# Eight modulation strips computed by GpSimd and ScalarE, and weight strips stored in 16 KB pieces

**Profile.** How to read it: one execution, slowest core, us unless ns; L and a number is a source line. 1 busy time by engine, 2 the same in 40 slices (tenths; PEclk the granted TensorE clock), 3 DMA queues, 4 the chain that set the end, 5 groups by cost and what they waited for, 6 DMA issues and landing times.

```text
span 1157.6 us, 24513 instructions
## 1 busy us (share of the span) xinstructions
PE 994.5 (86%) x9646; PEld 673.4 (58%) x9647; DVE 403.1 (35%) x847; ACT 338.3 (29%) x760; POOL 218.2 (19%) x330
## 2 busy tenths in 40 slices
PE   4799999999799878999998669999999869986581
PEld 2577776656555745666766357887555636654340
DVE  1533331089533611222222373223753622221114
ACT  3532232189521201111111453224752111111011
POOL 0000000000000143344443102900000233432221
PEclk9999999989899999999999779999999888998886
DMA  9997857480502959999999676225437789999983
GB/s 339 343 386 263 279 186 273 169 294 1 219 19 95 351 203 403 421 423 424 421 424 403 228 244 156 73 73 182 183 116 301 281 347 420 423 424 422 425 366 117
DMA packets 92967, 321.76 MB, mean 278 GB/s; under 512 B 21289, under 2 KB 33234, under 8 KB 80610
## 3 DMA queue, kind: packets, MB, share of 16 engines
q1 hardware_dynamic: 85026, 305.00, 68.4%
q0 software_dynamic: 7008, 12.62, 2.9%
q10 hardware_dynamic: 864, 3.15, 0.7%
HBM read 313.28 MB, written 13.99 MB: 283 GB/s over the span
## 4 chain that ended last, share of the span: by engine, by line
PE 67%; DMA 20%; DVE 6%; issue 4%; ACT 2%; SPq 1%; POOL 1%; POOLq 0%; DVEq 0%; ACTq 0%
PE ps L2006 21%; PE ps L1782 20%; DMA expert_sets<-in_moe_w_up_dram 12%; PE ps L1928 7%; PE ps L1666 5%; DMA kT<-in_ada_w_dram 3%; PE ps L1689 3%; PE ps L1833 2%; PE ps L1813 2%; DMA ring<-in_ada_w_dram 2%; PE ps L1855 1%; PE ps L1884 1%; DMA expert_rows<-moe,scatter_idx 1%; PE ps L1718 1%; DMA moe<-h_rows,gather_idx 1%
## 5 line engine op out<-in xcount | busy, mean ns | idle before, releaser
L2006 PE MATMUL ps<-expert_sets,moe 128*32 128x256 f32 x6304 | 369.5, 396 | 78.6 <-DMA expert_sets<-in_moe_w_up_dram 37.6
L2006 PEld LDWEIGHTS ps<-expert_sets,moe 128*32 128x32 f32 x6304 | 246.8, 114 | 200.6 <-issue 98.6
L1593 DVE STREAM_TRANSPOSE moe<-moe 128x256 f32<-128x256 f32 x70 | 45.8, 654 | 309.0 <-PE ps L2006 282.8
L1782 PE MATMUL ps<-w_high,x_high 128*128 128x512 f32 x352 | 142.3, 404 | 7.1 <-DVE x_low L509 5.4
L1782 PE MATMUL ps<-w_high,x_low 128*128 128x512 f32 x352 | 138.7, 394 | 0.0
L1782 PE MATMUL ps<-w_low,x_high 128*128 128x512 f32 x352 | 138.5, 393 | 0.0
L1121 ACT ACTIVATE moe<-ps 128x128 f32<-128x128 f32 x68 | 18.9, 278 | 337.3 <-PE ps L2006 333.9
L496 DVE TENSOR_TENSOR w_low<-ring,w_high 128x2048 fp32r<-128x2048 f32 x24 | 57.3, 2392 | 143.2 <-ACT w_high L493 143.2
L781 POOL MEMSET moe<- 128x128 f32 x2 | 0.4, 205 | 523.5 <-PE ps L1954 523.5
L807 POOL DMA_INDIRECT expert_rows<-moe,scatter_idx x74 | 75.8, 1025 | 79.3 <-POOL scatter_idx L844 57.0
L1782 PEld LDWEIGHTS ps<-w_high,x_high 128*128 128x128 f32 x352 | 66.8, 190 | 35.7 <-issue 19.3
(11 more groups left out here) (255 smaller groups left out, 1112.1 us busy)
## 6 DMA issues: line engine op xcount, KB each, us to landing
expert_sets<-in_moe_w_down_dram SPq DMA_DIRECT2D x32, 2048.0 KB, 21.4
expert_sets<-in_moe_w_gate_dram SPq DMA_DIRECT2D x30, 2048.0 KB, 18.3
expert_sets<-in_moe_w_up_dram SPq DMA_DIRECT2D x30, 2048.0 KB, 23.5
ring<-in_ada_w_dram SPq DMA_DIRECT2D x8, 2048.0 KB, 8.4
ring<-in_diff_w_qkv_dram SPq DMA_DIRECT2D x6, 2048.0 KB, 18.6
ada_spare<-in_ada_w_dram SPq DMA_DIRECT2D x6, 2048.0 KB, 11.5
ring<-in_na_w_qkv_dram SPq DMA_DIRECT2D x6, 2048.0 KB, 9.0
val<-in_ada_w_dram SPq DMA_DIRECT2D x5, 2048.0 KB, 13.0
```

Of the source, the lines that this page charges most:

```text
L1593: dve.transpose(blk_inT, blk_in[b].rearrange("p (j k) -> p k j", k=KC)).then_inc(m_xt[l], 1)
L1782: mm = pe.matmul(ps[:, n % 2], x_part[:, k, tok], w_part, start=(k == 0 and i == 0), stop=(k == KC - 1 and i == 2))
L2006: mm = pe.matmul(ps[g * SLOTS:(g + 1) * SLOTS, bank, 0:n_out], lhs_T[:, k, :], weights(k, g), start=(k == 0), stop=(k == n_chunks - 1), sk ...
```

**Old kernel.**

| | before |
|---|---|
| median of three runs | 1160.2 us (1159.24 to 1160.43) |
| the profiled execution, and its span | 1159.58 us, 1157.6 us |
| TensorE / VectorE / ScalarE / GpSimd busy | 994.5 / 403.1 / 338.3 / 218.2 us |
| first projection, 52 to 228 us: TensorE, ScalarE, GpSimd busy; bytes moved | 175.41, 47.36, 0.00 of 176 us; 263 GB/s |
| rate of strips (60 to 90 us), of expert weights (600 to 620 us) | 386 GB/s, 424 GB/s |
| modulation strip into `ring`: issue to landing, median | 8.4 us |
| expert rows into `val`: first issue, median to landing | 651.67 us, 4.5 us |

**Reference program.**

```python
silu_c, silu_cc = jax.nn.silu(c), jax.nn.silu(c_ctx)
for i in range(DEPTH):                                   # DEPTH = 2
    sh1, sc1, g1, sh2, sc2, g2 = jnp.split((silu_c @ ada_w[i] + ada_b[i])[:, None, :], 6, axis=-1)
    hl = modulate(rms_norm(x, norm1_g[i]), sh1, sc1)
    csh1, csc1, cg1, csh2, csc2, cg2 = jnp.split(silu_cc @ ada_w[i] + ada_b[i], 6)
    hc = modulate(rms_norm(ctx, norm1_g[i]), csh1, csc1)
    # i = 0: differential attention; i = 1: neighbourhood attention of the latent tokens
    ...
    x = x + g1 * yl
    hl = modulate(rms_norm(x, norm2_g[i]), sh2, sc2)
    ...                                                  # 16 experts, top 2
    x = x + g2 * y
```

**Modification.** Only strips 0 to 15 stay with TensorE: four ahead of the projection, one after every even job (0 to 22). Strips 16 to 23 are stored turned: the output column lies on the partition, the 1024 inputs along it. GpSimd multiplies each quarter (128 columns x 1024) by the latent conditioning, spread over all partitions, and ScalarE sums each quarter, two after each of jobs 5 to 20. Nothing of the modulation is left after the experts. All strips, of the projections too, are stored so that a partition's 16 KB are contiguous.

```diff
+ADA, ADA_QKV, ADA_SUMS = 12, 4, 16
...
-        ADA, ADA_QKV, ADA_LATE = 12, 4, 21
-        ADA_AFTER = {4 * (i // 3) + i % 3: ADA_QKV + i for i in range(ADA_LATE - ADA_QKV)}
+        ADA_AFTER = {2 * i: ADA_QKV + i for i in range(ADA_SUMS - ADA_QKV)}
+        QUARTERS = STRIP // P
+        QUARTERS_AT = {n: 2 for n in range(5, 21)}
+        VAL_SUMS = 5
...
             def add_ada(a, slot):
-                add("ada", a, (ada_w[a // ADA], a % ADA, s_ada, a + 1), slot)
+                if a < ADA_SUMS:
+                    add("ada", a, (ada_w, a, s_ada, a + 1), slot)
+                else:
+                    add("ada", a, (ada_w, a, s_dv, QUARTERS * (a - ADA_SUMS + 1)), slot)
...
                 add_qkv(0, 0)
                 add_ada(4, KT_STRIP)
+                add_ada(16, VAL_STRIP)
                 add_qkv(1, 2)
+                add_ada(5, 1)
+                add_ada(17, SPARE_STRIP)
+                add_ada(6, KT_STRIP)
+                add_ada(7, 1)
+                add_qkv(2, 0)
+                add_ada(8, 1)
+                add_ada(18, VAL_STRIP)
+                add_qkv(3, 2)
+                add_ada(19, SPARE_STRIP)
+                add_ada(9, 1)
+                add_ada(10, 1)
+                add_qkv(4, 0)
+                add_ada(20, VAL_STRIP)
+                add_ada(11, 1)
+                add_ada(21, SPARE_STRIP)
+                add_ada(12, 1)
+                add_qkv(5, 2)
+                add_ada(13, 1)
+                add_ada(22, SPARE_STRIP)
+                add_ada(14, 1)
+                add_ada(15, 1)
+                add_ada(23, SPARE_STRIP)
                 for j in range(2):
                     add_wo(j)
-                for a, slot in zip(range(ADA_LATE, 2 * ADA), (SPARE_STRIP, FRONT_STRIP, KT_STRIP)):
-                    add_ada(a, slot)
...
-                sp.dma_start(strip(l, j), src.rearrange("(k p) n -> p k n", p=P)[:, :, g * STRIP:(g + 1) * STRIP]) \
-                    .then_inc(s_ld[slot], 16)
+                sp.dma_start(strip(l, j), src[g].rearrange("p (k n) -> p k n", k=KC)).then_inc(s_ld[slot], 16)
...
-            load_strip(0, at[0]["ada", ADA_LATE])
-            front_blocks = sp.value_load(plan[0:1, N_EXP - 2:N_EXP - 1], min_val=1, max_val=MAX_BLOCKS)
-            sp.wait_ge(m_gu[0], front_blocks)
-            load_strip(0, at[0]["ada", ADA_LATE + 1])
             sp.wait_ge(m_dn[0], last_blocks + 1)
             load_strip(1, 0)
-            load_strip(0, at[0]["ada", ADA_LATE + 2])
             load_expert_rows(0, n0)
...
+            pool.wait_ge(s_cond, 4)
+            for a in range(ADA_SUMS, LAYERS * ADA):
+                wait_strip(pool, 0, at[0]["ada", a])
+                for c in range(QUARTERS):
+                    w = quarter(a, c)
+                    pool.tensor_tensor(w, w, cond_row[:], ALU.mult).then_inc(s_dm, 1)
...
+            def sum_quarter():
+
+                a, c = ADA_SUMS + quarters[0] // QUARTERS, quarters[0] % QUARTERS
+                w, col = quarter(a, c), QUARTERS * (a % ADA) + c
+                act.wait_ge(s_dm, quarters[0] + 1)
+                act.activation(w, w, ACT.Copy, accum_out=mod[:, 1, col, 1:2]).then_inc(s_dv, 1)
+                quarters[0] += 1
...
                     if l == 0 and n in ADA_AFTER:
                         copy_mod(ADA_AFTER[n])
+                    if l == 0:
+                        for _ in range(QUARTERS_AT.get(n, 0)):
+                            sum_quarter()
...
-                    copy_mod(ADA_LATE)
                     for half in range(2):
                         split_weights(act, 1, 0, half)
-                        copy_mod(ADA_LATE + 1 + half)
...
-                if l == 0:
-                    pe.wait_ge(s_cond, 4)
-                    mod_products(ADA_LATE)
-                    for a in range(ADA_LATE + 1, 2 * ADA):
-                        mod_products(a)
-                        mod_fold(a - 1)
-                    mod_fold(2 * ADA - 1)
...
+def turned_strips(w):
+
+    layers, _, n = w.shape
+    return w.reshape(layers, D, n // STRIP, STRIP // P, P).transpose(0, 2, 4, 3, 1).reshape(layers, n // STRIP, P, KC * STRIP)
```

More of the change, by code:

```diff
@@ L79 @@
                ("rev_group", N_GRP), ("token", TILES), ("dest", 2 * TILES), ("cos", 2 * 32), ("sin", 2 * 32),
-               ("valid", GRID_W), ("invalid", GRID_W), ("fold", 2)]
+               ("valid", GRID_W), ("invalid", GRID_W)]
 CONST_AT, _at = {}, 0
@@ L125, in constants @@
     put("invalid", np.where(valid, 0.0, -NEG))
-    put("fold", p[:, None] % 32 == np.arange(2)[None, :])
     return t
@@ L153, in build_trunk @@
         small_in = over("small_in", SET_KB[0] + 40, [P, D])
+        lam_rows = over("lam_rows", SET_KB[0] + 44, [P, 6 * HD])
         mod_part = over("mod_part", SET_KB[0] + 46, [P, STRIP])
         tm_ctx = over("tm_ctx", SET_KB[0] + 40, [P, CTX_TILES, D])
-        ada_front = over("ada_front", SET_KB[0], [P, KC, STRIP])
         ada_spare = over("ada_spare", EXTRA_KB, [P, KC, STRIP])
@@ L184, in build_trunk @@
         mod = sb("mod", [P, LAYERS, 48, 2])
-        mod_rows = sb("mod_rows", [P, P])
+        mod_rows = sb("mod_rows", [96, P])
         rw = sb("rw", [P, KC, N_EXP])
@@ L205, in build_trunk @@
         adab_rows = small_in[:, P:2 * P]
-        lam_in = small_in[:, 2 * P:2 * P + 4 * HD].rearrange("p (a b) -> p a b", b=HD)
-        lam_products = small_in[:, 4 * P:4 * P + 2 * HD].rearrange("p (a b) -> p a b", b=HD)
+        lam_in = lam_rows[:, 0:4 * HD].rearrange("p (a b) -> p a b", b=HD)
+        lam_products = lam_rows[:, 4 * HD:6 * HD].rearrange("p (a b) -> p a b", b=HD)
+        cond_row = small_in
         def tm(l, t):
@@ L257, in build_trunk @@
         blk_none = blk_last = moe_part(2048, DG)
-        late_part = moe_part(2816, STRIP)
         gate_tile = rows[:, 0, 0:DG]
@@ L293, in build_trunk @@
         s_set = sem("fills_done")
-        s_vec_t = sem("vectors_turned")
+        s_vec_t = sem("vectors_turned_or_spread")
         s_vec = sem("vectors_copied")
-        s_cond = sem("cond_ready")
+        s_cond = sem("cond_columns_or_rows_ready")
         s_lam = sem("lambda_steps")
@@ L299, in build_trunk @@
         s_v = sem("vector_steps")
+        s_dm = sem("mod_quarters_multiplied")
+        s_dv = sem("mod_quarters_summed")
         s_ada = sem("mod_products")
@@ L364, in build_trunk @@
         s_cb = [sem(f"combined_{l}") for l in range(LAYERS)]
-        s_fg = sem("final_gain_loaded")
         s_fms, s_frt = sem("final_mean_squares"), sem("final_roots")
@@ L371, in build_trunk @@
         s_out = sem("out_stored")
-        s_ld = [sem(f"strip_loaded_{s}") for s in range(7)]
+        s_ld = [sem(f"strip_loaded_{s}") for s in range(6)]
         QKV = [diff_w_qkv, na_w_qkv]
         WO = [diff_w_o, na_w_o]
-        ADA, ADA_QKV, ADA_LATE = 12, 4, 21
-        ADA_AFTER = {4 * (i // 3) + i % 3: ADA_QKV + i for i in range(ADA_LATE - ADA_QKV)}
-        ROWS_AFTER = next(n for n, a in ADA_AFTER.items() if a == ADA - 1) + 2
-        LATE_COLS = slice(4 * (ADA_LATE - ADA), 4 * ADA)
+        ADA_AFTER = {2 * i: ADA_QKV + i for i in range(ADA_SUMS - ADA_QKV)}
+        ROWS_AFTER = (next(n for n, a in ADA_AFTER.items() if a == ADA - 1) + 3, 11)
+        QUARTERS = STRIP // P
+        QUARTERS_AT = {n: 2 for n in range(5, 21)}
+        VAL_SUMS = 5
+        ALL_QUARTERS = QUARTERS * (LAYERS * ADA - ADA_SUMS)
         STRIP_AT = [ring[:, s] for s in range(3)] + [kT[:], val[:].rearrange("p t d -> p (t d)").rearrange("p (k n) -> p k n", k=KC)] \
-            + [ada_spare[:], ada_front[:]]
-        KT_STRIP, VAL_STRIP, SPARE_STRIP, FRONT_STRIP = 3, 4, 5, 6
+            + [ada_spare[:]]
+        KT_STRIP, VAL_STRIP, SPARE_STRIP = 3, 4, 5
         qkv_jobs, strips, at = [], [], []
@@ L416, in build_trunk @@
                 add_ada(4, KT_STRIP)
-                add_ada(5, VAL_STRIP)
+                add_ada(16, VAL_STRIP)
                 add_qkv(1, 2)
[L419 to L422, removed]
-                add_ada(10, 1)
[L424 to L427, removed]
-                add_ada(13, 1)
[L429 to L437, removed]
+                add_ada(5, 1)
[8 more added lines that the diff above has]
+                add_ada(9, 1)
+                add_ada(10, 1)
+                add_qkv(4, 0)
[4 more added lines that the diff above has]
+                add_qkv(5, 2)
+                add_ada(13, 1)
+                add_ada(22, SPARE_STRIP)
+                add_ada(14, 1)
+                add_ada(15, 1)
+                add_ada(23, SPARE_STRIP)
                 for j in range(2):
                     add_wo(j)
-                for a, slot in zip(range(ADA_LATE, 2 * ADA), (SPARE_STRIP, FRONT_STRIP, KT_STRIP)):
-                    add_ada(a, slot)
             else:
@@ L451, in strip, with quarter @@
             return STRIP_AT[strips[l][j][4]]
+        def quarter(a, c):
+            return strip(0, at[0]["ada", a]).rearrange("p k n -> p (k n)")[:, c * D:(c + 1) * D]
         def before_in_slot(l, slot, j):
```

(78 more changed lines are left out.)

**After the run.** Change in run time: +0.72%.

| | before | after |
|---|---|---|
| median | 1160.32 us (1159.24 to 1161.32) | 1168.45 us (1167.68 to 1168.84) |
| ratio after / before | | 1.0072, 95% interval 1.0055 to 1.0088 |
| span of the profiled execution | 1157.6 us | 1167.0 us |
| first job of the first projection starts | 45.49 | 47.63 |
| its last job ends | 227.42 | 248.71 |

The kernel became 0.7% slower. The ledger of the profiled spans: the first job starts 2.1 us later; from there to the end of the projection it takes 201.1 instead of 181.9 us (+19.2); from there to layer 1's first job 442.9 instead of 450.1 (-7.2); the rest is 4.7 shorter. Together +9.4 us.

A forecast was written before the change was run, and what follows sets the result against it. The prediction took in-order TensorE as saturated in the first projection, fed by transfers before it. Its terms, -11.5 - 3 + 16 + 3 + 2 - 7, gave -0.5 us; leaning to a small gain, it said 1156 us, 1145 to 1166.

The forecast's parts named there:

- The stall of about 16 us at strip 23: First projection: strip 23 queued behind strip 15; the chain to TensorE's copy makes 22 us against 5.5 us of TensorE work.
- Between the layers 7 us less: Between the layers: without the late strips' traffic, ScalarE starts weighing expert rows near 653 instead of 659.60, 7 us gained.
- The five strips taken from TensorE: First projection: five modulation strips leave saturated TensorE, at 2.29 us each, 11.5 us gained.
- Strip 22 behind strip 13 makes the same knot, with about 3 us.: First projection: strip 22, queued behind strip 13, stalls TensorE about 3 us, less than strip 23 as more jobs lie between.
- 2 us of slowed clock: First projection: TensorE's slowed clock after the stall may cost 2 us.
- The 18.00 us landing of the fifth strip, and what precedes it, should come some 3 us sooner.: Ahead of the first projection: transfers feed TensorE, and strips at 388 GB/s against expert weights' 422 leave some 3 us to gain.
- bad case: GpSimd and ScalarE slow each other, strip 22's knot grows to 8 us, the stall to 20: 1168 us; slower had 0.24.
- The lean to a gain: Whole kernel: a small gain expected if GpSimd has less fixed cost or large pieces land quicker; faster had 0.52.

**Why the prediction was wrong.**

The forecast was 1156 us, a small gain with a range of 1145 to 1166; the kernel took 1168.45 us, 0.7% more than before.

**The main cause.** ScalarE works in order and waits, after jobs 17 to 20 of the first projection, for quarters of strips 22 and 23 that have only just been requested, while TensorE needs what ScalarE would do next. The load of strip 23 stands behind that of strip 15, whose buffer is freed by TensorE's product after job 20. TensorE stood idle for 5.7 us at strip 22 and 14.3 us at strip 23. With nothing but these sums moved behind later jobs the kernel took 1147.48 us, 21 us less than with them as placed and 1.1% less than the kernel before: first to last job of the projection fell from 201.1 to 179.7 us, and TensorE's waits of 15.6 us for a copied product and 4.4 us for a weight split went.

**Where the mechanism was right.** That ScalarE would hold TensorE up at strips 22 and 23 was forecast, with 16 + 3 us of stall; 20.0 us of idle TensorE came. The stall of about 16 us at strip 23 was 14.26 us. Its terms: the strip landed 12.6 us after its issue (13.4 forecast), two quarters took GpSimd 4.65 us (6.2 forecast). The Trainium skill, page "GPSIMD Engine Reference", section "Elementwise — side-by-side cycle accounting", gives 4497 ns for 2048 fp32 elements of a two-input pass; by it 1024 would take about 2.25 us, an estimate. The trace agrees: 2.34 to 2.4 us where VectorE left GpSimd alone. Between the layers 7 us less were forecast, and 7.3 were measured from the end of the projection to the weighing of expert rows (432.1 to 424.8); in the kernel before with only the 16 KB pieces 2.3 of them came. The five strips taken from TensorE were priced at 11.5 us; with GpSimd's and ScalarE's new work left out the projection took 172.1 us, against 181.9 before: 9.8 less, and a wait of 2.1 us for strip 9 is in it.

**The steps that failed** are sizes in the sum, a wait that was read as worth more than it was, and a term that was missing:

- *"Strip 22 behind strip 13 makes the same knot, with about 3 us."* Together with the stall at strip 23 and 2 us of slowed clock the forecast had 21 us for ScalarE's sums; they cost 27.0 us (the projection took 201.1 us with them and 175.5 without, and 1.4 us of slower clock in the first job of the latter are not theirs). The knot at strip 22 cost 5.7 us of idle TensorE and 1.5 us of slowed clock (the half job behind it took 4.44 us; another in this projection took 2.97). The job behind strip 23's stall ran 1.2 us longer as well (6.96 against 5.72), so the clock behind the two stalls cost 2.7 us at least. The load of strip 22 did not start behind strip 13's (178.50 us) but at 181.20, when ScalarE's own sum of strip 21 freed its buffer. And the forecast followed only the copies of products. ScalarE also makes the high half of the next weight strip; that waited until 202.66 us, VectorE's low half followed, and TensorE's job stood for 4.42 us between its halves.
- *"The 18.00 us landing of the fifth strip, and what precedes it, should come some 3 us sooner."* The strips did come faster: between 26 and 30 us they moved at 430 GB/s in the kernel after and at 387 before. But TensorE hardly waited for this landing. In the kernel before its first job ended at 51.18 us and the product of the fifth strip began at 51.60. Of TensorE's two waits for strips in this buffer, 6.5 us together, the first strip's took 6.1 and this one 0.4. So the landing alone could give 0.4 us; for 3 us the first job had to come sooner too:

```profile
PE ps L1689 <- DMA kT<-in_ada_w_dram: 6.5, 2, 6.1
```

  In the kernel after, the first job started 2.1 us later instead (47.63 against 45.49 us). TensorE, idle for 3.20 us before its product of strip 2, was then granted the lower of its two clocks, 1.2 GHz (0.51 of the full clock from 26 to 36 us): the product took 3.64 us where one takes 1.92 at 2.4 GHz. The timeline of TensorE in the kernel after (start us, us, instructions, idle before them), then in the kernel before with nothing but its strips stored in 16 KB pieces, then in the kernel after with only ScalarE's sums moved:

```profile
26.36 3.64 PE L1691 MATMUL ps<-ring,cond 128*32 128x512 f32 x16 [3.20 <-DMA ring<-in_ada_w_dram]
...
34.30 2.65 PE L1691 MATMUL ps<-ring,cond 128*32 128x512 f32 x16
```

```profile
26.55 1.92 PE L1688 MATMUL ps<-ring,cond 128*32 128x512 f32 x16 [1.24 <-DMA ring<-in_ada_w_dram]
...
31.44 1.92 PE L1688 MATMUL ps<-ring,cond 128*32 128x512 f32 x16 [0.28 <-DMA ring<-in_ada_w_dram]
```

```profile
26.30 1.92 PE L1691 MATMUL ps<-ring,cond 128*32 128x512 f32 x16 [1.57 <-DMA ring<-in_ada_w_dram]
```

  In the last two the strip came at almost the same time, after 1.24 and 1.57 us of idling; the clock held, and the first jobs started at 44.05 and 43.78 us. The last one runs the same program as the kernel after up to there, so the 2.1 us belong to that execution and are not shown to be a cost of the change. What the start is worth shows at the product of the fifth strip: in the five traces with 16 KB pieces it began between 50.9 and 53.3 us, against 51.6 before, and with the pieces alone at 51.3. That is 0.3 us sooner, not 3.
- *The missing term: VectorE beside GpSimd.* The forecast had no price for it; its bad case names GpSimd and ScalarE slowing each other, not VectorE. In the kernel after, two VectorE passes of 1225 ns took 3202 ns on average while GpSimd multiplied. With ScalarE's sums left out in both, the projection was 3.3 us shorter without GpSimd's products than with them (172.1 and 175.5 us); 1.4 of these are a slower clock in the first job, ahead of GpSimd's first pass, so 1.9 us are GpSimd's, from one execution of each. The Trainium skill, page "SBUF — State Buffer", section "SBUF: two separate sides", says that GpSimd and a VectorE pass with two SBUF inputs exclude each other at a shared pair of ports for a whole instruction. The trace agrees: passes with one PSUM operand kept their time (691 ns before, 692 after), passes with two SBUF operands of 425 ns took 1454 on average, and single GpSimd passes rose from 2.4 to 4.5 us.
- *The lean to a gain.* The sum itself came to -0.5 us, and the forecast was then put 4 us below the time before, on the hope that GpSimd and the landings would be quicker. They were quicker (4.65 instead of 6.2 us, 12.6 instead of 13.4), and that is 2.4 us of the stall; the terms that were too small outweighed it. The bad case that the forecast named, both engines slowed and the knots grown, to 1168 us, gave the time that came, and had a chance of 0.24. That its figure fits is partly luck: ScalarE was not slowed (its sums took 1.05 to 1.07 us, beside GpSimd or not), the knot at strip 22 did grow (5.7 us idle, where 8 were named), the stall at strip 23 did not (14.26, where 20 were named), and the start, which it left at 3 us gained, came 2.1 us later.

**The sum as measured**, in spans: first job +2.1; strips off TensorE -9.8; GpSimd beside VectorE +1.9; ScalarE's sums as placed +27.0; between the layers -7.2; the rest from layer 1's first job on -4.7; together +9.4 us, each rounded (the medians differ by 8.1). The forecast had -3, -11.5, nothing, +21, -7 and nothing. Each term is read from one execution of each kernel. The -4.7 us were not traced to a cause: 2.6 of them lie in layer 1's projection, where in the trace before a job ran on the slower clock, and single executions of the unchanged kernel differ by as much. That stays open.

**What to carry to other kernels.**

When work is moved to idle engines, check each engine that works in order for what stands *behind* its new wait: here ScalarE stood for 23.7 us before a 1.06 us pass, with copies for TensorE behind it, because the pass's input was queued behind a load that only TensorE could release. Follow the circle (who frees the buffer, what the load stands behind, who waits for the result, who waits for that engine) for the last items, where no slack has been built up; putting eight of 32 sums a few jobs later was worth 21 us. Read all of an in-order engine's next steps, not only the one that the change touches. And before an earlier landing is priced, look how long the engine waits for it when it is ready for the data: here that was 0.4 us behind an 18 us transfer.

**What the runs showed of the hardware.**

- A VectorE pass with two SBUF operands and a GpSimd pass with two delay each other: 1225 became 3202 ns on VectorE, 2.4 became up to 4.5 us on GpSimd.
- TensorE's clock at its product of strip 2, in six traces: after 3.20 us of idling it took 3.64 us and after 3.25 us 2.52, in part or whole on the lower granted clock; after 1.24, 1.57, 1.74 and 2.15 us it took 1.92, on the full one. One and the same program start gave either, and its first job came at 47.63 or 43.78 us.
- A strip stored in 16 KB pieces, loaded behind another, still took 12.6 us to land. From 60 to 70 us strips moved at 386 GB/s in the kernel before and at 436 with the 16 KB pieces alone, but the median landing of strips into `ring` did not fall (8.4 us before, 8.8 after, 9.4 with the pieces alone, up to 320 us).
